# Splitting the halo's attention unit by head and fetching the output weights in quarters

### Which function is being tuned?

```python
proj = rmsnorm(x, pre_mix_g) @ w_in
q_a, k_a, v_a, q_b, k_b, v_b, f_b = split(proj)
o_a = swa_sink_attention(q_a, k_a, v_a, sinks)       # 16 heads, 2 KV heads, window 128, ALiBi
log_f = log_sigmoid(f_b + b_forget)
o_b = forgetting_attention(q_b, k_b, v_b, log_f)     # 16 heads of 64, causal, over all keys:
#   s = q.k / 8 + c[t] - c[s], c = cumsum(log_f);  p = softmax(s);  o = p @ v
mix = concat(rmsnorm(o_a), rmsnorm(o_b)) @ w_out
x = x + rmsnorm(mix, post_mix_g)
u = causal_dwconv(rmsnorm(x, pre_ffn_g) @ w_up)      # width 3: needs rows before the own block
x = x + rmsnorm((gelu(u_gate) * u_val) @ w_down, post_ffn_g)
```

### What does the change do?

The foxh unit of a head pair becomes two units, one for each head (`eo` 0 and 1), which share one output. The first is put between the two local units, the second after them; each fills the first half of its score bank. In the weighted group of such a unit, `O` and `s` of one head alternate. The four fetches of output weights are issued one each after the local outputs of head pairs 0, 1, 3 and 5, in the first slot of a pass.

```diff
--- before.py
+++ after.py
@@ -136,9 +136,11 @@
             blocks = [(m + 1, "prev", None), (m + 2, "cur", None)]
         for n, (b, side, mb) in enumerate(blocks):
             out.append(("swa", o, n == 0, n == len(blocks) - 1, (m, kv, b, side, mb)))
+            if with_halo and n == 0:
+                out.append(("foxh", o + 1, True, False, (hp, 0)))
         o += 1
         if with_halo:
-            out.append(("foxh", o, True, True, (hp,)))
+            out.append(("foxh", o, False, True, (hp, 1)))
             o += 1
             if hp >= 6:
                 out.append(("swah", o, True, True, (hp - 6,)))
@@ -155,7 +157,7 @@
             mine = [i for i, u in enumerate(units) if u[0] == "fox" and u[4][0] == hp and u[4][1] // 8 == q]
             last = mine[-1]
             if with_halo:
-                last = [i for i, u in enumerate(units) if u[0] == "foxh" and u[4][0] == hp][0]
+                last = [i for i, u in enumerate(units) if u[0] == "foxh" and u[4][0] == hp][-1]
             loads.append((hp, q, mine[0], last))
     return loads
 
@@ -734,9 +736,8 @@
             e.dma_start(out=wd[piece][:], in_=w_down_v[:, piece * 4:(piece + 1) * 4,
                                                       nt * 512:(nt + 1) * 512]).then_inc(s_wd[piece], 16)
 
-        def wo_load():
-            for nt in range(4):
-                e.dma_start(out=wo[:, nt], in_=w_out_v[:, :, nt * 512:(nt + 1) * 512]).then_inc(s_wo[nt], 16)
+        def wo_load(nt):
+            e.dma_start(out=wo[:, nt], in_=w_out_v[:, :, nt * 512:(nt + 1) * 512]).then_inc(s_wo[nt], 16)
 
         for p, slots in enumerate(PASSES):
             for si, slot in enumerate(slots):
@@ -775,8 +776,8 @@
                         e.tensor_tensor(out=sq[:, kv * 4:kv * 4 + 4, m * 128:(m + 1) * 128], in0=v, in1=v, op=ALU.mult)
                         e.tensor_tensor(out=onT[:, kv * 4:kv * 4 + 4, m * 128:(m + 1) * 128], in0=v, in1=gv,
                                         op=ALU.mult).then_inc(s_on, 1)
-                        if si == 0 and m == 0 and kv == 0:
-                            wo_load()
+                        if si == 0 and 2 * m + kv in (0, 1, 3, 5):
+                            wo_load((0, 1, 3, 5).index(2 * m + kv))
                     elif kind == "foxh":
                         c = 8 + place[0]
                         e.tensor_tensor(out=sqh[:, c, :], in0=s1[:, 0:NHQ], in1=s1[:, 0:NHQ], op=ALU.mult)
@@ -971,18 +972,17 @@
                                            lhsT=KaT[:, kv, blk, :], rhs=hview(qs, kv, eo)[:, :, m * 128:(m + 1) * 128],
                                            start=False, stop=True)
                     elif kind == "foxh":
-                        hp = place[0]
-                        if hp == 0:
+                        hp, eo = place
+                        if hp == 0 and eo == 0:
                             e.wait_ge(s_tabh, 16 * 8)
                             e.wait_ge(s_tabhw, 16 * 3)
-                        for eo in range(2):
-                            e.matmul(S[:, eo * 512:eo * 512 + 28 * NHQ], lhsT=identb[:],
-                                     rhs=hmaskf[:].rearrange("p j q -> p (j q)"), start=True, stop=False)
-                            for j in range(28):
-                                b, cnt = where[hp, j // 8]
-                                ins = e.matmul(S[:, eo * 512 + j * NHQ:eo * 512 + (j + 1) * NHQ],
-                                               lhsT=kt[b][:, eo, (j % 8) * 128:(j % 8 + 1) * 128],
-                                               rhs=qhF[:, 2 * hp + eo, :], start=False, stop=(j == 27))
+                        e.matmul(S[:, 0:28 * NHQ], lhsT=identb[:],
+                                 rhs=hmaskf[:].rearrange("p j q -> p (j q)"), start=True, stop=False)
+                        for j in range(28):
+                            b, cnt = where[hp, j // 8]
+                            ins = e.matmul(S[:, j * NHQ:(j + 1) * NHQ],
+                                           lhsT=kt[b][:, eo, (j % 8) * 128:(j % 8 + 1) * 128],
+                                           rhs=qhF[:, 2 * hp + eo, :], start=False, stop=(j == 27))
                     else:
                         kv = place[0]
                         e.matmul(S[:, 0:512], lhsT=identb[:], rhs=hmasks[:], start=True, stop=False)
@@ -1024,17 +1024,13 @@
                             ins = e.matmul(s[eo * 64:eo * 64 + 64, :], lhsT=onesb[:, 0:64],
                                            rhs=P[:, eo * 512:eo * 512 + 512], start=first, stop=last)
                     elif kind == "foxh":
-                        hp = place[0]
+                        hp, eo = place
                         for j in range(28):
                             b, cnt = where[hp, j // 8]
-                            for eo in range(2):
-                                e.matmul(O[eo * 64:eo * 64 + 64, 0:NHQ], lhsT=vg[b][:, j % 8, eo * 64:eo * 64 + 64],
-                                         rhs=P[:, eo * 512 + j * NHQ:eo * 512 + (j + 1) * NHQ],
-                                         start=(j == 0), stop=(j == 27))
-                            for eo in range(2):
-                                ins = e.matmul(s[eo * 64:eo * 64 + 64, 0:NHQ], lhsT=onesb[:, 0:64],
-                                               rhs=P[:, eo * 512 + j * NHQ:eo * 512 + (j + 1) * NHQ],
-                                               start=(j == 0), stop=(j == 27))
+                            e.matmul(O[eo * 64:eo * 64 + 64, 0:NHQ], lhsT=vg[b][:, j % 8, eo * 64:eo * 64 + 64],
+                                     rhs=P[:, j * NHQ:(j + 1) * NHQ], start=(j == 0), stop=(j == 27))
+                            ins = e.matmul(s[eo * 64:eo * 64 + 64, 0:NHQ], lhsT=onesb[:, 0:64],
+                                           rhs=P[:, j * NHQ:(j + 1) * NHQ], start=(j == 0), stop=(j == 27))
                     else:
                         kv = place[0]
                         for blk in range(8):
@@ -1262,8 +1258,7 @@
                             e.activation(out=P[:], in_=S[:], func=AF.Exp, bias=mbias[:, mb:mb + 1]).then_inc(s_exp, 1)
                     elif kind == "foxh":
                         n = 28 * NHQ
-                        e.activation(out=P[:].rearrange("p (a t) -> p a t", a=2)[:, :, 0:n],
-                                     in_=S[:].rearrange("p (a t) -> p a t", a=2)[:, :, 0:n], func=AF.Exp).then_inc(s_exp, 1)
+                        e.activation(out=P[:, 0:n], in_=S[:, 0:n], func=AF.Exp).then_inc(s_exp, 1)
                     else:
                         e.activation(out=P[:, 0:512], in_=S[:, 0:512], func=AF.Exp).then_inc(s_exp, 1)
                 U0 += len(units)
```

### What does the profiler show before the change?

One profiled execution on the slowest core, in us unless ns is written; L12 is line 12 of the kernel. 1 busy time (PEld: TensorE's weight loads), 2 busy tenths in 40 slices (PEclk: granted clock), 3 DMA queues, 4 the chain that ended last, 5 costly groups with the idle time before them and its releaser, 6 DMA issues.

```text
span 3976.5 us, 62229 instructions; the slowest of 8 cores (3966.5 to 3976.5 us)
## 1 busy us (share of the span) xinstructions
PE 3738.0 (94%) x23127; PEld 1720.3 (43%) x23127; DVE 1498.5 (38%) x1838; ACT 1613.8 (41%) x2258; POOL 426.0 (11%) x725
## 2 busy tenths in 40 slices
PE   5999999999987998899999999988787999999999
PEld 3547884432233223444444444422333444444444
DVE  4521111122225334555555400344575555554003
ACT  4521110177854884344444300276464444443001
POOL 0000000011110111111111111022030111111110
PEclk9999999999988999899999999989898999999999
DMA  9643334375322324766665555684245856564556
GB/s 226 207 73 62 60 59 71 70 118 93 68 73 81 78 55 106 106 75 75 70 79 65 89 79 75 178 144 109 87 99 109 103 66 84 72 77 88 75 78 174
DMA packets 404873, 373.55 MB, mean 94 GB/s; under 512 B 60098, under 2 KB 365250, under 8 KB 394927
## 3 DMA queue, kind: packets, MB, share of 16 engines
q0 software_dynamic: 282800, 174.28, 35.0%
q1 hardware_dynamic: 121779, 195.29, 17.7%
HBM read 482.30 MB, written 61.47 MB: 137 GB/s over the span
## 4 chain that ended last, share of the span: by engine, by line
PE 86%; DVE 6%; DMA 3%; ACT 2%; issue 2%; SPq 0%; another core or an unknown queue 0%; POOL 0%; DVEq 0%; ACTq 0%; POOLq 0%
PE bank L1126 31%; PE bank L904 12%; PE bank L1143 11%; PE Sx L951 8%; PE bank L897 6%; PE OS L1013 5%; PE OS L1016 3%; PE bank L1095 3%; PE bank L1152 2%; ACT o_junk L1285 1%; DMA out<-d_x1q 1%; DVE z_OC L1527 1%; DVE m_mix L1549 1%; DVE m_mix L1553 1%; DMA p_x<-xx 1%
## 5 line engine op out<-in xcount | busy, mean ns | idle before, releaser
L1126 PE MATMUL bank<-k_h2T,u_wu 128*128 128x512 bf16 x5632 | 1233.9, 380 | 1.4 <-ACT k_h2T L1301 1.4
L1126 PEld LDWEIGHTS bank<-k_h2T,u_wu 128*128 128x128 bf16 x5632 | 545.0, 98 | 648.5 <-issue 7.1
L1352 ACT ACTIVATE u_ue<-bank 128x512 f32<-128x512 f32 x352 | 210.6, 598 | 719.6 <-PE bank L1126 719.6
L904 PE MATMUL bank<-p_hT,p_w 128*128 128x512 bf16 (+1 forms) x2176 | 475.6, 379 | 9.4 <-DMA p_w<-w_in 9.4
L1629 DVE SCALAR_TENSOR_TENSOR u_yb<-u_ue,c_cwT,u_yb 128x512 f32<-128x512 f32 x352 | 264.5, 751 | 537.2 <-ACT u_yb L1355 537.2
L1256 ACT ACTIVATE y_pt<-Sx 128x1024 bf16<-128x1024 f32 x384 | 392.1, 1024 | 82.7 <-PE Sx L951 58.4
L904 PEld LDWEIGHTS bank<-p_hT,p_w 128*128 128x128 bf16 x2176 | 211.4, 98 | 252.9 <-issue 17.1
L1632 DVE SCALAR_TENSOR_TENSOR u_yb<-u_ue,c_cwT,u_yb 128x512 f32<-128x512 f32 x352 | 264.4, 751 | 37.7 <-DVE u_yb L1629 1.4
L1355 ACT ACTIVATE u_yb<-bank,c_cbT,c_cwT 128x512 f32<-128x512 f32 x352 | 271.9, 773 | 0.0
L1095 PE MATMUL bank<-k_wo,k_onT 128*128 128x512 bf16 x1024 | 238.1, 394 | 11.3 <-DVE m_mix L1600 11.3
L897 PE MATMUL bank<-p_w,p_hT 128*128 128x256 bf16 (+1 forms) x2432 | 245.2, 264 | 0.0
(11 more groups left out here) (204 smaller groups left out, 3827.6 us busy)
## 6 DMA issues: line engine op xcount, KB each, us to landing
u_wu<-w_up POOLq DMA_DIRECT2D x88, 1024.0 KB, 15.9
p_x<-xx SPq DMA_DIRECT2D x32, 1024.0 KB, 7.6
p_w<-w_in POOLq DMA_DIRECT2D x17, 1024.0 KB, 14.2
k_wo<-w_out POOLq DMA_DIRECT2D x8, 2048.0 KB, 53.4
m_xb<-xx SPq DMA_DIRECT2D x16, 1024.0 KB, 7.9
x1d<-m_mix SPq DMA_DIRECT2D x16, 1024.0 KB, 4.8
u_wd<-w_down POOLq DMA_DIRECT2D x32, 512.0 KB, 6.4
v_wdv<-w_down POOLq DMA_DIRECT2D x32, 512.0 KB, 6.4
```

What stands on the lines that cost most here:

```text
L904: ins = e.matmul(ps[:, 0:wid], lhsT=Wt[:, c, col:col + 128], rhs=hT[:, c, tok:tok + wid], start=(c == 0), stop=(c == 15))
L1126: ins = e.matmul(bank[u % 6][:], lhsT=Wu[:, c, lo:lo + 128], rhs=h2T[:, c, s * 512:(s + 1) * 512], start=(c == 0), stop=(c == 15))
```

### How fast was the old version?

| what | before |
|---|---|
| median time, us | 3978.64 |
| profiled execution: time / span, us | 3978.14 / 3976.5 |
| TensorE busy, whole span | 3738.0 us, 94% |
| 805 to 1177 us (attention of slot 3): TensorE, VectorE, ScalarE busy | 344.44, 99.09, 277.89 us |
| weighted group of one foxh unit (112 matmuls) | 851.63 to 853.52 us |
| output weights, one quarter (2 MB), median from issue to landing | 53.4 us |

### What did the forecast say?

TensorE was taken to set the pace in the first attention stage with the halo. Lost overlap +7, waits on VectorE -3.5 and loads -4 us summed to about 0: 3978 us, range 3968 to 3988.

### What happened to the run time?

Run time stayed within half a per cent, up by 0.38%.

The changed kernel is slower: the ratio of its runs to those of before is 1.0038, 95% interval 1.0022 to 1.0054, which on 3978.64 us is +15 us (+9 to +21). The raw medians of all runs, 3997.93 and 3980.73 us, also hold executions in which one die was slowed as a whole; the ratio leaves those out. The profiled execution of the changed kernel took 3994.66 us.

The account below looks back on a forecast made before the run.

Parts of the forecast that it names:

- the price of the lost overlap: First attention stage with halo: weighted matmuls lose column-half overlap, 24 ns each, 0.8 us more per pair, 7 us over eight.
- the strongest way to end slower: Each halo weighted matmul takes 0.03 us, +13 us, only half the waits hidden: 3988 us; slower by over 0.2%: 0.18.
- The waits: At the next head pair's first weighted matmul, longer TensorE work hides perhaps 3 to 4 us of waiting on VectorE.
- The fetches: Output weights fetched in quarters over six head pairs take away about 4 us of TensorE's waits on key and value loads.

### Why was the prediction wrong?

The prediction was "no change", 3978 us in 3968 to 3988 us. The kernel became 0.38% slower, about 3994 us.

**The main cause.** Splitting the halo unit by head made `O` and the sums `s` of the same head alternate on the same half of TensorE's columns. Before, each matmul of 64 weight columns and 8 moving columns had a partner on the other half, and the pair took 31 ns; after, each takes 31 ns alone, 1.7 us more per head pair at full clock, 14 us over eight. With it came more time at 1.2 GHz, 61 us of the stage instead of 33 as a mean of cores. With the sums moved to the other half of the columns, and nothing else changed (the kernel then leaves out the right sums and serves as a time only), the stage went from 378.6 to 354.4 us and the kernel from 0.38% slower to 0.23% faster than before: 24 us. The two loops swapped in the kernel before, so that one head follows the other, cost 0.31%. With both half units behind the local units, and the rest of the change as it is, the kernel was 0.30% slower: their place is not the cause.

**The step that failed: the price of the lost overlap, in both of its parts.**
- The prediction saw that the overlap would go, and priced it at 24 ns for each weighted matmul, from the score matmuls (0.68 us for 28), so +7 us. It is 31 ns, +14 us. The score matmul has 128 weight columns, the weighted one 64: the nearest row was another form. Why it is 31 and not 24 no run shows. The prediction named 0.03 us each, +13 us, as the strongest way to end slower, with 3988 us; that was the right price of the work, and the time still came out 6 us above it.
- It had no term for the clock, whose loss in the stage rose from 16.6 to 30.3 us, as much as the matmuls themselves. With the overlap lost, the stage lost 30.3 us to the clock; with the overlap kept and all else equal, 9.8 us. A trace of the changed kernel shows the fall inside the run of 8-column matmuls, with TensorE recorded as busy for the whole of the 8 us window before and of the one that holds it. The Trainium skill, page "TensorE: Matmul & The Clock Gate", section "Why this matters for your kernels", says to keep gaps between bursts of matmuls short so that the clock stays up. The trace does not contradict that, but it shows a fall without a gap.

**The waits: right in mechanism, too small.** It said that the new order frees no bank sooner, and that longer TensorE work would hide 3 to 4 us of the waits on VectorE. In the mean of cores they went from 9.6 to 1.7 us, twice that. And it was the longer work that hid them: with the overlap restored and the same order of units, they stood at 8.2 us again.

**The fetches: right in direction, too small.** It gave the quarters 4 us. Alone on the kernel before, they took 10.9 us off the stage and 0.26% off the kernel: waits on loads fell by 4.7 us, gaps without a named releaser by 2.4, and the clock's loss by 5.3 (that the gaps and waits had brought the clock down fits the place of two of its falls, but is not shown). In the changed kernel this gain is not there to be seen: with the loops swapped in the kernel before, and no quarters, the stage took 374.3 us; with quarters, the split and both halves behind the local units, 374.9. The gaps had gone by the swapped loops already (1.5 and 1.8 us are left). The traces show the clock's loss rise from 22.0 to 25.9 us as the waits on loads fall from 3.4 to 0.8; why that loss grew is left open.

**The sum, as measured on the stage.** Between before and after, as a mean of cores, TensorE's busy time less the clock's loss grew by 14 us (323.1 to 337.0) and the clock's loss by 14; waits on VectorE shrank by 7.9 us, those on loads by 4.5, gaps without a named releaser by 2.3 and a wait on GpSimd by 1.3: together some 12 us, as measured. The prediction had +7 for the first, nothing for the second, and -3.5 and -4 for the waits on VectorE and on loads. By runs it is: fetches -10.9, the split and its new order with the overlap kept -1.4 (355.8 to 354.4 us, about the spread between cores), the overlap lost +24.2, together +11.9 of 366.7 us. Whether the new order of units gives anything is not settled by the -1.4. The price of the lost overlap is not one number: it was 24.2 us in the changed kernel, where the clock's loss rose by 20.5 us with it, and 7.6 us in the kernel before, where that rose by 5.4 us and more idle time was there to fill. Why the clock differs so much between the two is open.

The Trainium skill, page "TensorE: Matmul & The Clock Gate", section "Part 3: Packing small matmuls — row/col tiling", says that matmuls on different groups of columns run at the same time. The trace agrees: a pair in 31 ns across the halves, 31 ns for one within a half.

### What carries over to other kernels?

When two matmuls use half of TensorE's columns each, the order of issue decides whether they overlap: look in the chain for "x2" in one step, and keep neighbours on different halves when loops are reordered or a unit is split. Here a longer stretch of tiny matmuls cost twice, once in its own time and once in the clock of what followed, so price both. Waits that vanish from a profile prove nothing if the engine that waited has become slower.

### What did the runs show of the hardware?

- 64 weight columns, 8 moving columns: 31 ns for each on the same half of the columns (46 steps from 942.78 to 944.21 us in the changed kernel), 31 ns for two on different halves (112 in 1.9 us before). With 128 weight columns it was 24 ns each (28 in 0.68 us). The Trainium skill, page "TensorE: Matmul & The Clock Gate", section "Wait — 56ns, not 53.3ns?", gives about 25 ns as the least distance from one matmul's start to the next; the 24 ns fit that, the 31 ns lie above it, and two matmuls within 31 ns on different halves lie below it.
- The granted clock went from 2.4 to 1.2 GHz while TensorE was recorded as busy without a gap, in a run of 8-column matmuls. With the same matmuls paired across the halves it held 2.4 GHz at the same place, and a core spent 20 us of the stage at 1.2 GHz instead of 61.
- While 8 MB of weights were landing, a load of values took 12.15 us, where the one just before the fetch took 6.59, and TensorE had a gap of 1.95 us that no semaphore explains. With 2 MB at a time TensorE waited 0.4 us on loads as a mean of cores instead of 5.1, and the gap was not there. The gap was gone on seven of eight cores with the 8 MB at once too, when one head followed the other. What it is, no run here shows.
